# First attention with packs: other order of the partial sums on VectorE, and the sum of the weights placed in the first value unit

## The edit

It reorders instructions; none is added or dropped. On VectorE the function that makes the sums of weights is called in two halves, (0, 3) and (1, 2), so that other work can stand between them; shifts, totals, lows, additions into qk and the normalisation change places. On ScalarE two highs, the exponentials and the reciprocal change places. On TensorE the sum of the weights of round p-1 moves from pack 2, ahead of its last product, to the first value unit, ahead of the scores.

```diff
@@ TensorE
                         if (j, k) == (6, 3):
+                            if p:
+                                second_part(p - 1, 38)
                             scores(p, 0)
                             scores(p, 1)
...
-                    if g == 2:
-                        second_part(p - 1, 38)
-
@@ ScalarE
                 for p in range(1, KD):
+                    high(p, 0, 3)
                     snap(p, 0, 1)
-                    high(p, 0, 3)
                     high(p, 1, 0)
...
                     snap(p, 1, 1)
+                    weights(p - 1, False)
                     high(p, 2, 0)
                     snap(p, 1, 3)
                     snap(p, 1, 4)
+                    weights(p - 1, True)
                     high(p, 2, 1)
-                    weights(p - 1, False)
                     high(p, 2, 2)
-                    weights(p - 1, True)
                     last_sum(p, 1)
...
                     last_sum(p, 2)
-                    reciprocal(p - 1)
 
                     if p + 1 < KD:
                         high(p + 1, 0, 0)
+                        reciprocal(p - 1)
                         take(p, 6)
@@ VectorE
+                    if made_of == (1, 2):
+                        dve.wait_ge(B["sum"], 4 * m + 2)
+                        dve.tensor_tensor(made[:, 2], made[:, 3], blocks[:, 2 * a], ALU.add).then_inc(B["sum"], 1)
+                        dve.wait_ge(B["sum"], 4 * m + 3)
+                        dve.tensor_tensor(made[:, 1], made[:, 2], blocks[:, 2 * a + 1], ALU.add).then_inc(B["sum"], 1)
+                        return
...
                 for p in range(1, KD):
+                    sums(p, 1, (0, 3))
                     weight_low(p, 0, 3)
-                    weight_sums(p, 1)
                     add_sum(p, 0, 2)
+                    sums(p, 1, (1, 2))
                     tops(p - 1)
                     weight_low(p, 1, 0)
                     add_sum(p, 0, 5)
                     weight_low(p, 1, 1)
                     add_sum(p, 0, 6)
+                    shift(p - 1, False)
                     weight_low(p, 1, 2)
-                    shift(p - 1, False)
                     weight_low(p, 1, 3)
 
+                    shift(p - 1, True)
+                    sums(p, 2, (0, 3))
                     add_sum(p, 1, 2)
-                    shift(p - 1, True)
-                    weight_sums(p, 2)
+                    add_sum(p, 1, 5)
+                    sums(p, 2, (1, 2))
+                    add_sum(p, 1, 6)
                     weight_low(p, 2, 0)
-                    add_sum(p, 1, 5)
                     weight_low(p, 2, 1)
-                    add_sum(p, 1, 6)
                     weight_low(p, 2, 2)
-                    total(p - 1, 1)
                     weight_low(p, 2, 3)
+                    for plane in (1, 2, 3):
+                        total(p - 1, plane)
 
                     add_sum(p, 2, 2)
                     value_low(p, 6)
-                    total(p - 1, 2)
                     add_sum(p, 2, 5)
+                    add_sum(p, 2, 6)
                     value_low(p, 7)
-                    total(p - 1, 3)
-                    add_sum(p, 2, 6)
                     value_low(p, 8)
 
                     if p + 1 < KD:
-                        weight_sums(p + 1, 0)
+                        sums(p + 1, 0, (0, 3))
+                        sums(p + 1, 0, (1, 2))
+                        weight_low(p + 1, 0, 0)
                         normalise(p - 1)
-                        weight_low(p + 1, 0, 0)
                         scored_far(p)
```

More of the change, by code:

```diff
@@ L3542, in load_of, with sums @@
                     dve.wait_ge(s_load[u % RING], (u // RING + 1) * 16)
-                def weight_sums(p, g):
+                def sums(p, g, made_of):
                     m, u = attend_pack(p, g), st["u0"] + 9 * p + 2 * g
@@ L3559, in weight_sums @@
                         dve.tensor_tensor(made[:, 0], blocks[:, 2 * a], blocks[:, 2 * b], ALU.add).then_inc(B["sum"], 1)
[L3560 to L3563, removed]
                 def weight_low(p, g, step):
@@ L3707, in attend1 @@
                 scored_far(0)
-                weight_sums(1, 0)
+                sums(1, 0, (0, 3))
+                sums(1, 0, (1, 2))
                 scored_near(0)
```

## What the kernel has to compute

```python
def _dilated_attention_mixer(x, w_qkv, w_out):
    qkv = (x @ w_qkv).reshape(B, S, N_DIL_GROUPS, 3, N_HEADS, HEAD_DIM)
    for g, (window, dil) in enumerate(DIL_CONFIGS):        # (128,1), (512,4), (2048,16)
        o, l = _dilated_group(qkv[:, :, g, 0], qkv[:, :, g, 1], qkv[:, :, g, 2], window, dil, slopes[g])
    wts = jax.nn.softmax(jnp.stack(lses), axis=0)
    o = jnp.sum(wts[..., None] * jnp.stack(outs), axis=0)
    return o.reshape(B, S, ATTN_WIDTH).astype(x.dtype) @ w_out
```

## Baseline

| what | before |
|---|---|
| median time | 3456.55 us |
| profiled execution, its time | 3457.38 us |
| profiled execution, its span | 3455.6 us |
| TensorE busy (matmul) | 3383.1 us, 98% |
| VectorE busy | 2526.8 us, 73% |
| ScalarE busy | 1727.8 us, 50% |
| 1211 to 1690 us (rounds 1 to 7 and the end of the attention): TensorE / VectorE / ScalarE busy | 451.06 / 350.78 / 226.19 us of 479 |

### Its profile

One profiled execution on the slowest core, in us unless ns is written; L12 is line 12 of the kernel. 1 busy time (PEld: TensorE's weight loads), 2 busy tenths in 40 slices (PEclk: granted clock), 3 DMA queues, 4 the chain that ended last, 5 costly groups with the idle time before them and its releaser, 6 DMA issues. The chain is left out here.

```text
span 3455.6 us, 65714 instructions
## 1 busy us (share of the span) xinstructions
PE 3383.1 (98%) x25107; PEld 3156.8 (91%) x25107; DVE 2526.8 (73%) x3722; ACT 1727.8 (50%) x2636; POOL 136.1 (4%) x130
## 2 busy tenths in 40 slices
PE   9999999999999999999999999999999999999998
PEld 8998899989998988888899989999999998799987
DVE  6886888877887777777788865557786367867863
ACT  4553655535554544444555535545555344455552
POOL 0100202000200200000002000000000000000000
PEclk9999999999999999999999999999999999999999
DMA  4333223332333222222223332112223221122232
GB/s 141 108 110 111 88 83 110 111 108 86 110 109 110 88 80 80 68 74 86 74 93 103 113 100 74 65 64 68 92 97 104 88 79 44 37 74 93 97 104 80
DMA packets 89676, 311.33 MB, mean 90 GB/s; under 512 B 10816, under 2 KB 15296, under 8 KB 89472
## 3 DMA queue, kind: packets, MB, share of 16 engines
q1 hardware_dynamic: 89056, 307.19, 27.1%
q0 software_dynamic: 416, 1.29, 0.1%
HBM read 306.34 MB, written 2.10 MB: 89 GB/s over the span
## 5 line engine op out<-in xcount | busy, mean ns | idle before, releaser
L860 PE MATMUL ps<-x_hi,w_hi 128*128 128x264 f32 (+2 forms) x1840 | 572.5, 311 | 2.6 <-ACT pair L2827 0.9
L860 PE MATMUL ps<-x_hi,w_lo 128*128 128x264 f32 (+2 forms) x1840 | 562.8, 306 | 0.0
L860 PE MATMUL ps<-x_lo,w_hi 128*128 128x264 f32 (+2 forms) x1840 | 561.9, 305 | 0.0
L860 PE MATMUL ps<-h_hi,w_hi 128*128 128x264 f32 (+3 forms) x1296 | 410.8, 317 | 5.4 <-DVE h_lo L3139 2.0
L860 PE MATMUL ps<-h_hi,w_lo 128*128 128x264 f32 (+3 forms) x1296 | 399.8, 308 | 0.0
L860 PE MATMUL ps<-h_lo,w_hi 128*128 128x264 f32 (+3 forms) x1296 | 399.1, 308 | 0.0
L860 PEld LDWEIGHTS ps<-x_hi,w_hi 128*128 128x128 f32 x1840 | 347.1, 189 | 31.9 <-issue 10.2
L860 PEld LDWEIGHTS ps<-x_hi,w_lo 128*128 128x128 f32 x1840 | 347.7, 189 | 14.8
L860 PEld LDWEIGHTS ps<-x_lo,w_hi 128*128 128x128 f32 x1840 | 346.3, 188 | 15.8
L2932 DVE TENSOR_TENSOR w_lo<-raw,w_hi 128x1024 fp32r<-128x1024 f32 x214 | 260.9, 1231 | 110.9 <-ACT w_hi L1792 106.9
L955 PE MATMUL ps<-t_hi,w_hi 128*128 128x256 f32 x1152 | 322.6, 280 | 0.0
(11 more groups left out here) (415 smaller groups left out, 8849.3 us busy)
## 6 DMA issues: line engine op xcount, KB each, us to landing
raw<-wstream SPq DMA_DIRECT2D x577, 512.0 KB, 3.3
res<-xT SPq DMA_DIRECT2D x8, 256.0 KB, 7.5
out<-res SPq DMA_DIRECT2D x8, 256.0 KB, 2.2
near_bias<-consts POOLq DMA_DIRECT2D x1, 512.0 KB, 4.0
g_chunk<-consts POOLq DMA_DIRECT2D x1, 264.0 KB, 3.1
g_keep<-consts POOLq DMA_DIRECT2D x1, 256.0 KB, 3.2
par<-params SPq DMA_DIRECT2D x1, 232.5 KB, 7.5
far_bias<-consts POOLq DMA_DIRECT2D x1, 128.0 KB, 2.6
```

What stands on the lines that cost most here:

```text
L860: m = pe.matmul(ps[:, bank, 0:n], w[:, slot, wt, :], x[:, k, c0:c0 + n], start=first and q == 0, stop=last and q == 2)
```

## On the chip

New time over old: 0.9887, so faster.

The changed kernel takes 3418.2 us (3417.31 to 3418.51, 4 runs) against 3456.7 us (3456.31 to 3458.26, 4 runs) in the same comparison: a ratio of 0.9887, with a 95% interval of 0.987 to 0.9905. It is 38.5 us faster. The profiled execution went from a span of 3455.6 us to 3416.2 us, 39.4 us less.

What follows compares the result with a forecast made beforehand. TensorE, busy 98% of the span, was taken to bound the kernel. Two removed waits of 26 to 27 us plus about 2 us of pipeline drains made 28 us, giving 3428.5 us, range 3424 to 3441.

Steps and rivals of the forecast that it cites:

- the first wait: Middle pack's fourth product waits for VectorE's addition into qk, seven times, 16.6 us in all; claimed to go wholly.
- TensorE bounds the kernel: Whole kernel: TensorE is busy 98% of the span, so only its idle time in this stage can be won.
- the addition into qk for which the middle pack's fourth product waits: VectorE, middle pack: would end near 1296.9 instead of 1299.9 us; TensorE needs it at about 1297.5.
- the totals, moved up by roughly 8 us: VectorE: totals move before pack 2's additions, roughly 8 us earlier, so the idle 1.49 us ahead of the weights' sum goes.
- reciprocal and normalisation: They come later relative to the values, but end about 5 us before the transposes of the values ask for them.
- the placement of the sum of the weights: TensorE: moved four steps into the first value unit, helping remove the idle 1.49 us; its own 1.08 us work stays.
- the second wait: TensorE's sum of the weights waits for VectorE's totals, eight times, 10.6 us; 7/8 or a little more claimed to go.
- each stall costs 0.1 to 0.2 us beyond its idle time: TensorE: each stall also drains the matmul pipeline, so 14 stalls give about 2 us more.
- 16.6 for the first, 7/8 or a little more of 10.6 for the second: Gain from TensorE's two waits in the first attention: 26 to 27 us, about 28 us with pipeline drains.
- The strongest way to slower: Reordered far shift and exponentials cause two new 2.5 us TensorE waits in each of seven rounds: 3464 us; slower 0.04.

## Looking back

### Why the kernel became faster, and where the prediction was right and wrong

The main cause: TensorE, which bounds the kernel, stood still twice in each of seven rounds of the first attention for work that VectorE did late, 2.4 us for an addition into qk and 1.5 us for the totals, 27.0 us in all, and the new order on VectorE removes both. The whole change without the new place of the sum of the weights gave 3420.5 us against 3455.63 us. Putting the first wait alone back into the changed kernel cost 19 us (3437.19 us), and putting both back, the first a little longer than it was, gave 3460.49 us, slightly more than the kernel before. The rest of the gain is 3.1 us of matmul time, and about 8 us for five stretches in which TensorE ran at half clock (1.2 GHz) after a long stall; the kernel after has none in these rounds.

Point by point:

- That TensorE bounds the kernel and that only its idle time counts: right. Matmul busy share went from 98% to 99%.
- That the addition into qk for which the middle pack's fourth product waits would end 0.6 us before TensorE needs it: right. It ends at 1290.92 us in the traced round and the product starts at 1291.50, directly behind the one before. VectorE even waits 0.2 us for TensorE ahead of it.
- That the totals, moved up by roughly 8 us, come early enough for the sum of the weights: right. They end 8.6 us after the start of that product, where they ended 15.3 us after it, 6.7 us earlier. That reciprocal and normalisation would end some 5 us before the transposes of the values: right, 1312.9 against 1318.09 us.
- That the placement of the sum of the weights takes part in removing the second wait: it would alone (with the placement alone the 1.49 us waits go and the kernel takes 3441.15 us), but beside the earlier totals it isn't needed; without it the changed kernel loses 1.3 us by the rounds of its trace, from 58.51 to 58.69 us each (3420.5 against 3418.2 us in all).
- That each stall costs 0.1 to 0.2 us beyond its idle time, 2 us in all: somewhat low. In rounds at full clock TensorE is busy 58.95 us before and 58.51 us after, 0.44 us a round, 3.1 us in all. About 0.25 us of it goes with the long stall: with that wait alone put back into the changed kernel at 1.6 us a round, TensorE was busy 58.76 us. The other 0.2 us goes with the place of the sum of the weights.
- The step that failed is the sum, "16.6 for the first, 7/8 or a little more of 10.6 for the second" and 2 us of refill, 28 us. The waits measured 27.0 us, and what they cost beyond their idle time 3.1 instead of 2 us. What failed it is that it had no term for TensorE's clock: five of the seven rounds before hold a stretch at half clock behind the long stall and last 64.4 instead of 62.8 us. Five times 1.57 us is 7.9 us, most of the distance from 3428.5 to 3418.2 us. The page's line of the clock in 40 slices shows 9 in every slice, so that it can't be seen there; the windows by round give it away, 0.97 against 1.00.
- The strongest way to slower, new waits of TensorE because the far shift stands ahead of a low and the exponentials ahead of snaps and highs: it did not happen. No such wait is seen in the changed kernel. With the far shift put back behind the low, it was the old order that made TensorE wait for a snap, 0.3 us a round.

What is shown of the clock is that these stretches go with the stalls: with both waits put back they stood in all seven rounds, with neither in none, and with the longer one alone in none to three (the shorter one alone was not run). What is not shown is that the second, shorter stall brings them by its own idle time. The clock fell at instants that keep their own time, 61.44 or 64.85 us apart or sums of the two, whatever the rounds lasted. Of the fourteen stalls of 2.4 us, in the kernel before and in the one with the new place of the sum of the weights alone, the eight with a stretch end between 1.4 us ahead of such an instant and 0.3 us behind it, the six without 1.7 us or more ahead of the next. By these traces, then, where the stalls happened to fall has a part in the count of five, and so in the 38.5 us. The length of a stall counts too, since none of 20 stalls of 1.5 to 1.6 us was followed by a stretch, but it does not decide alone: with the wait for the addition put back alone and made 2.7 us long, six of seven stalls had none. How the two work together stays open. The stretches were counted in one traced execution of each kernel.

The Trainium skill, page "TensorE: Matmul & The Clock Gate", section "HAM oscillation — how this bites in real kernels", tells of a kernel that waits about 3 to 5 us for data between bursts of matmuls and starts every next burst at half clock. The trace agrees in kind, not in size or regularity: waits of 2.4 us were enough here, and in five rounds of seven, not in each, a round became 1.57 us longer.

### What to carry to other kernels

Where TensorE is busy 98% of the span, price a recurring stall by the length of the round and not by its idle time alone: cut the trace into rounds, and see whether they come in two lengths and what clock was granted in each. Here 27.0 us of waits were worth 38.5 us. Seven like rounds are not seven cases: look where each stretch at half clock begins, as rounds of equal length can repeat one case seven times (one stretch in seven under rounds of 61.4 us, seven in seven under rounds of 64.7 us, with long stalls of 2.7 us in both). Of two additions or lows that the off-path engine can do in either order, the one that TensorE's next product waits for goes first, and when one part of a change removes a wait, test whether another part that was meant for it still does anything.

### What the runs showed of the hardware

- A stall of 2.4 us was enough for half clock soon after TensorE resumed, in five of seven cases in the kernel before. The stall of 1.5 us that came 14 to 15 us later in each round never had a stretch right behind it.
- The stretches begin at instants that keep their own time: seven of them 64.85 us apart under rounds of 64.7 us; three of them 61.44 and 184.32 us apart under rounds of 61.1 to 62.7 us. Two kernels whose long stalls were equal (2.7 us), one of them with the stall of 1.5 us besides, had one stretch and seven, with rounds of 61.4 and 64.7 us.
- The clock can fall while TensorE still stands: with the wait for the addition put back 3.1 us long in the first round, it fell at 1235.50 us and TensorE resumed at 1235.82.
- A full stop of TensorE between two products costs 0.22 to 0.25 us beyond the idle time shown (58.73 us busy in a round with one stall of 2.7 us and 58.76 with one of 1.5 us, against 58.51 us with none).
- The sum of the weights placed between two products of a pack costs 0.2 us a round more than ahead of the scores (58.69 against 58.51 us), with no wait at either place.
